# Two VectorE products and eight TensorE products of the RWKV-7 mixer change places

## The chip, the core and the metric

The kernel runs on one core of a Trainium2 chip. The metric is the device time of one execution, in microseconds (us); less is better. The inputs are float32, the sequence is 256 tokens long and the model width is 1024, so nearly all of the time goes into products of large weight matrices with a 1024 x 256 activation.

## What is computed

The program is two blocks one after the other, of two layers each. The first has SwiGLU layers around a token mixer of sparse and latent attention, the second has a recurrent mixer in layer 0 and an RWKV-7 mixer in layer 1, each followed by cross-attention and a squared-ReLU MLP. Only the RWKV-7 mixer is touched. Cut to what matters:

```python
def rwkv7_mixer(x, mu, w_rkv, w0, w1, w2, a0, a1, a2, ...):
    r = (x + xx * mu[0]) @ w_rkv[0]
    k = (x + xx * mu[2]) @ w_rkv[1]
    v = (x + xx * mu[3]) @ w_rkv[2]
    w_log = -softplus(-(w0 + tanh(xw @ w1) @ w2)) - 0.5
    decay = exp(-exp(w_log))
    a = sigmoid(a0 + (xa @ a1) @ a2)
    kk = normalised(k * k_k)                 # per head of 64
    k = k * (1.0 + (a - 1.0) * k_a)
    # scan over t:  state = state * decay + (state @ -kk) (kk * a)' + v k' ;  y = state @ r
    bonus = sum(r * k * r_k, per head) * v
    out = (group_norm(y) * gn_g + gn_b + bonus) * g
    return out @ w_o
```

The scan is done in four chunks of 64 tokens, with products of matrices within a chunk. For that, each operand is first multiplied by a running decay: kk\*a and k by exp(+sum of rates), r by exp(-sum), kk by exp(-sum before this token).

## The kernel before

**Weights.** They stream through a ring of 8 slots of 128 x 1024 float32, filled by SyncE's queue. For a product of full precision each chunk is split in two: ScalarE copies it into its upper half (`weight_upper`, line 2457, four buffers), VectorE subtracts that from the chunk and leaves the lower half in the ring (`weight_lower`, line 1734). TensorE then makes one output tile of 128 rows from one chunk with 24 matmuls (`project`, line 771; every matmul has line 599), and waits for both halves before the first. Which split stands where in an engine's program is set by `due()` and `work_ahead()`: ahead of a wait, the engine first writes down the splits of the chunks that are near enough in TensorE's order. What an engine has in its program, it runs in that order.

**The mixer.** TensorE makes k, then r, then v (`items(1)`, `items(0)`, `items(2)`: eight chunks each), with small products in between. The splits of the eight chunks of v thus lie on VectorE among the elementwise work that prepares the scan, in `delta_mixer` of VectorE (lines 2240 to 2330):

- `decay_sum`: the running sum of the rates, into `xn`. From it ScalarE makes `kt_` = exp(+sum) (line 2912, `exp_minus`), then `exp_plus` = exp(-sum) (line 2913), and later exp(-sum before) in `sg_t` (line 2916).
- `rkr` (line 2279, eight instructions of 128 x 256): r\*k\*r_k into `rkr_t`, which is the tile `xn` again. It therefore waits for ScalarE's last reading of `xn`, the second exponential. This is what the change's title calls a receptance product (r is the receptance).
- `b_scaled` (line 2283, one instruction of 128 x 2048): `bt` = `aa_t` \* `kt_`, the rate product. It reads `kt_` and nothing of `exp_plus`. When it is done GpSimd multiplies `kt_` by k in place, eight instructions of 128 x 256 (`k_scaled`, line 3088).
- `ar[:, 1]` (line 2285) and `ar[:, 0]` (line 2288): r and kk with their decays, 128 x 2048 each.
- the bonus (line 2293): v times the sums per head, four instructions of 128 x 512.

`delta_core` of TensorE (line 1469) comes after the eight chunks of v. It waits until ScalarE has copied the last tile of v out of its bank, transposes v (m = 0: 16 matmuls of line 1485, in banks 0 to 3), makes the sums per head of `rkr` (`same_head("bonus", ...)`, 8 products of 128 x 256 with a mask of ones, banks 4 to 7), then transposes `ar[:, 0]` (m = 1: 128 small matmuls), `bt` and `kt_` (m = 2, 3). Each transposed half is copied out by ScalarE (line 2940) before the banks are used again, since m = 0 to 3 share banks 0 to 3. Then come the products of the chunks (`mats_raw`), which VectorE waits for.

In what follows, "chunk 3 of v" is `("b_w_rkv", 2 * KD + 3)`, counted from 0.

Of the kernel before, what the change touches and what calls it, by code (L numbers as in the profile page):

```python
# [7 lines left out]
ALU = mybir.AluOpType  # L8
# [190 lines left out]
class Ledger:  # L199
# [24 lines left out]
    def of(self, name, key):  # L224

        if self.seen is None:
            return self.sem("first_writing"), 1
        sem, count, taken = self.seen[(name, key)]
        if (name, key) in self.events:
            taken = self.events[(name, key)][2]  # L230
        if not self.fixed:
            self.taken = max(self.taken, taken)
        return self.sem(sem), count


def program(nc, dram, out, seen, stream):

    ctx = ExitStack()
    with ctx:
        led = Ledger(nc, ctx, seen)  # L240
        did, of = led.did, led.of
# [306 lines left out]
        def _(pe):  # L548
# [808 lines left out]
            def same_head(name, src, ready, at=0):  # L1357

                for k in range(KD):
                    b = at + k // 2  # L1360
                    if k % 2 == 0:
                        refill(b)
                    pe.wait_ge(*of(ready, k))
                    mn = mm(cols(b, S, (k % 2) * S), const("same_head"), src[:, k, :], True, True)
                    if k % 2:
                        mn.then_inc(*did("head_spread", (name, k // 2)))
                        readers[b] = [("head_used", (name, k // 2))]
# [100 lines left out]

            def delta_core():

                for k in range(KD):
                    pe.wait_ge(*of("rkv", (2, k)))
                for m, src in enumerate((v_t, ar[:, 0], bt, kt_)):
                    for q in range(QT):
                        b = 2 * (q % 2)
                        refill(b, b + 1)
                        for k in range(KD):
                            if m == 1:
                                for e in range(2):
                                    ts = slice(q * P + e * CH, q * P + (e + 1) * CH)  # L1480
                                    for p in range(2):
                                        mn = mm(bank[eh[p], b + e, k * CH:(k + 1) * CH], src[eh[p], k, ts],
                                                ident[eh[p], eh[p]], True, True)
                            else:
                                mn = nc.tensor.transpose(bank[:, b + k // 4, k % 4 * P:(k % 4 + 1) * P],  # L1485
                                                         src[:, k, q * P:(q + 1) * P], ident)
                        mn.then_inc(*did("tm_raw", (m, q)))
                        readers[b] = readers[b + 1] = [("tm", (m, q))]
                    if m == 0:
                        pe.wait_ge(*of("delta_consts_in", 0))  # L1490
                        same_head("bonus", rkr_t, "rkr", at=4)
                        pe.wait_ge(*of("ar", 0))
                        pe.wait_ge(*of("k_scaled", KD - 1))

# [224 lines left out]
        def _(dve):  # L1719
# [522 lines left out]
            def delta_mixer(i):  # L2242
                dve.wait_ge(*due("normed2", ((i, 0), KD - 1)))
                V.tensor_scalar(xx[:, :, 0:1], xn[:, :, 0:1], -1.0, None, ALU.mult).then_inc(*did("xx", 0))
                for k in range(KD):
                    shifted(4, k)
                dve.wait_ge(*due("xx", 0))
                dve.wait_ge(*due("rkv_raw", (3, KD - 1)))
                shifted_halves(1)
                dve.wait_ge(*due("rkv_raw", (4, KD - 1)))  # L2250
                shifted_halves(0)
                for k in range(KD):
                    dve.wait_ge(*due("xs_lower", (1, k)))
                    shifted(5, k)
                dve.wait_ge(*due("rkv_raw", (1, KD - 1)))
                shifted_halves(2)

                dve.wait_ge(*due("head_root", "kk"))
                step(V.tensor_scalar(stat[:, 0, :], stat[:, 0, :], 1e-12, None, ALU.max))
                step(V.reciprocal(stat[:, 0, :], stat[:, 0, :]))  # L2260
                widen("kk", 0)
                dve.wait_ge(*due("delta_consts_in", 0))
                for k in range(KD):
                    dve.wait_ge(*due("lora_out", (3, k)))
                    V.tensor_tensor_scan(xn[:, k, :], const("within"), sg_t[:, k, :], 0.0, ALU.mult,
                                         ALU.add).then_inc(*did("decay_sum", k))
                for b in range(4):
                    dve.wait_ge(*due("head_spread", ("kk", b)))
                    dve.wait_ge(*due("kk", 2 * b + 1))
                    ks, ps = pair(4 + b)  # L2270
                    ks = slice(2 * b, 2 * b + 2)
                    V.tensor_tensor(kk_t[:, ks, :], kk_t[:, ks, :], ps, ALU.mult).then_inc(
                        *did("head_used", ("kk", b)))
                dve.wait_ge(*due("exp_plus", 0))
                dve.wait_ge(*due("before_sum", KD - 1))
                for k in range(KD):
                    dve.wait_ge(*due("rkv", (0, k)))
                    dve.wait_ge(*due("k_mixed", k))
                    V.scalar_tensor_tensor(rkr_t[:, k, :], r_t[:, k, :], vec("r_k", k), k_t[:, k, :],
                                           ALU.mult, ALU.mult).then_inc(*did("rkr", k))  # L2280
                dve.wait_ge(*due("rkv", (2, 0)))
                dve.wait_ge(*due("kk_a", 3))
                step(V.tensor_tensor(bt, aa_t, kt_, ALU.mult), [("b_scaled", 0)])
                dve.wait_ge(*due("rkv", (2, 2)))
                step(V.tensor_tensor(ar[:, 1], r_t, exp_plus, ALU.mult))
                dve.wait_ge(*due("rkv", (2, 3)))
                dve.wait_ge(*due("exp_before", 0))
                V.scalar_tensor_tensor(ar[:, 0], kk_t, -1.0, sg_t, ALU.mult, ALU.mult).then_inc(*did("ar", 0))
                for b in range(4):
                    dve.wait_ge(*due("head_spread", ("bonus", b)))  # L2290
                    ks, ps = pair(4 + b)
                    ks = slice(2 * b, 2 * b + 2)
                    V.tensor_tensor(bonus[:, ks, :], v_t[:, ks, :], ps, ALU.mult).then_inc(
                        *did("head_used", ("bonus", b)))
                delta_core()

                for b in range(4):
                    dve.wait_ge(*due("head_spread", ("mean", b)))
                    ks, ps = pair(b)
                    V.scalar_tensor_tensor(xn[:, ks, :], ps, -1.0 / RN, xn[:, ks, :], ALU.mult, ALU.add).then_inc(  # L2300
                        *did("head_used", ("mean", b)))
                dve.wait_ge(*due("head_sums", "var"))
                step(V.tensor_scalar(stat[:, 3, :], bank[:, 6, 0:QT * RH], 1.0 / RN, GN_EPS, ALU.mult, ALU.add),
                     [("head_var", 0), ("head_sums_read", "var")])
                dve.wait_ge(*due("head_root", "var"))
                step(V.reciprocal(stat[:, 3, :], stat[:, 3, :]))
                widen("var", 3)
                for b in range(4):
                    dve.wait_ge(*due("head_spread", ("var", b)))
                    ks, ps = pair(b)  # L2310
                    V.tensor_tensor(xn[:, ks, :], xn[:, ks, :], ps, ALU.mult).then_inc(*did("head_used", ("var", b)))
                for k in range(KD):
                    if k % 2 == 0:
                        dve.wait_ge(*due("head_used", ("var", k // 2)))
                    step(V.scalar_tensor_tensor(xn[:, k, :], xn[:, k, :], vec("gn_g", k), bonus[:, k, :],
                                                ALU.mult, ALU.add))
                    V.scalar_tensor_tensor(xn[:, k, :], xn[:, k, :], vec("gn_b", k), g_t[:, k, :],
                                           ALU.add, ALU.mult).then_inc(*did("delta_out", k))
                    for done in [k - 1] * (k > 0) + [k] * (k == KD - 1):
                        lower(xn_hl, done, xn[:, done, :], ("delta_upper", done),  # L2320
                              ("delta_lower", ((i, 0), done)))
# [896 lines left out]
```

## Time and profile before

| what | value |
|---|---|
| median of 3 runs | 2165.87 us |
| lowest, highest run | 2165.18, 2171.82 us |
| the profiled execution: its time | 2166.67 us |
| the profiled execution: first to last instruction (span) | 2164.8 us |
| mean granted TensorE clock | 0.995 of full speed |
| busy: TensorE, VectorE, ScalarE, GpSimd | 97%, 70%, 54%, 17% |

The profile shows for each engine when an instruction starts, how long it takes, how long the engine stood idle before it and which other engine's instruction ended that idle time. PE is TensorE, DVE is VectorE, ACT is ScalarE, POOL is GpSimd. Between the last and the first instruction and the ends of the execution lie 1.9 us. The stage of the change is at 1697 to 1741 us; in it TensorE is idle 1.4 us, 2.7 us and 0.4 us in the stretches 1696.9 to 1707.1, 1707.1 to 1725 and 1725 to 1740.8.

### The profile page before, as it was taken

What the parts mean: (1) busy time and instruction counts of PE and PEld (TensorE: products, weight loads), DVE (VectorE), ACT (ScalarE), POOL (GpSimd) and SP (SyncE); (2) the same over time, 40 slices, a digit from 0 to 9 for tenths busy, and PEclk for the clock granted to TensorE, in tenths of its full rate; (3) what the DMA queues carried; (4) which work ended last, traced back from release to release, by engine and by line L of the source; (5) the groups of instructions that cost most, each with busy time, mean ns of one, the idle gap of its engine ahead of it and who ended that gap; (6) DMA issues with size and microseconds to landing.
All of it is one profiled execution on the core that took longest, in us unless ns stands there. A gap on an engine that the chain in (4) does not pass through costs nothing.

```text
span 2164.8 us, 40536 instructions
## 1 busy us (share of the span) xinstructions
PE 2110.1 (97%) x16664; PEld 1896.5 (88%) x16664; DVE 1522.0 (70%) x2114; ACT 1167.1 (54%) x2030; POOL 375.6 (17%) x357
## 2 busy tenths in 40 slices
PE   8999999999999999999999999999999988999998
PEld 5888989988888889899888998988888878898887
DVE  6897757788779878577776687477568643647753
ACT  4564456665546544576655575465447532446542
POOL 0131022111102110221011002120142640123001
PEclk9999999999999999999999999999999998999999
DMA  8987762567768877625566544355553400434552
GB/s 311 363 297 272 265 251 92 177 240 266 245 229 302 290 250 273 244 92 181 208 217 211 188 166 160 131 176 187 185 163 129 166 4 3 149 127 163 190 184 98
DMA packets 116679, 424.66 MB, mean 196 GB/s; under 512 B 12944, under 2 KB 14736, under 8 KB 115600
## 3 DMA queue, kind: packets, MB, share of 16 engines
q1 hardware_dynamic: 112896, 409.52, 53.9%
q10 hardware_dynamic: 3600, 12.55, 1.6%
q8 instruction: 133, 2.18, 0.4%
q14 instruction: 50, 0.41, 0.1%
HBM read 418.35 MB, written 3.67 MB: 195 GB/s over the span
## 4 chain that ended last, share of the span: by engine, by line
PE 85%; DVE 6%; issue 4%; ACT 3%; POOL 1%; DMA 1%; SPq 0%; POOLq 0%; DVEq 0%; ACTq 0%
PE banks L599 83%; DVE weight_lower L1734 1%; POOL heap L3028 1%; PE banks L1133 1%; DMA weight_ring<-w_ada_dram 1%; PE banks L1554 0%; ACT weight_upper L2457 0%; ACT xn_t L2635 0%; DVE heap L2074 0%; DVE xn_t L1952 0%; DVE xn_t L1955 0%; ACT heap L2668 0%; DVE heap L2140 0%; DVE heap L2161 0%; PE banks L1485 0%
## 5 line engine op out<-in xcount | busy, mean ns | idle before, releaser
L1734 DVE TENSOR_TENSOR weight_lower<-weight_ring,weight_upper 128x1024 fp32r<-128x1024 f32 x580 | 741.5, 1286 | 267.0 <-ACT weight_upper L2457 265.7
L599 PE MATMUL banks<-xn_halves,weight_upper 128*128 128x512 f32 (+1 forms) x3680 | 809.7, 342 | 0.9 <-DVE xn_halves L2057 0.7
L2457 ACT ACTIVATE weight_upper<-weight_ring 128x1024 fp32r<-128x1024 f32 x580 | 608.2, 1054 | 300.5 <-PE banks L599 201.4
L599 PEld LDWEIGHTS banks<-xn_halves,weight_upper 128*128 128x128 f32 x3680 | 619.2, 190 | 64.0 <-issue 1.4
L599 PE MATMUL banks<-xn_halves,weight_lower 128*128 128x256 f32 x2832 | 525.5, 284 | 2.2 <-DVE weight_lower L1734 1.3
L599 PEld LDWEIGHTS banks<-xn_halves,weight_lower 128*128 128x128 f32 x2832 | 436.7, 191 | 25.9 <-DVE weight_lower L1734 2.1
L599 PE MATMUL banks<-hidden,weight_upper 128*128 128x512 f32 x1216 | 312.0, 395 | 0.6 <-DVE heap L2199 0.6
L3028 POOL TENSOR_TENSOR heap<-heap 128x256 f32<-128x256 f32 x120 | 122.0, 1021 | 878.8 <-ACT heap L2752 591.2
L599 PEld LDWEIGHTS banks<-hidden,weight_upper 128*128 128x128 f32 x1216 | 215.6, 188 | 40.0 <-DVE heap L2199 0.7
L1745 DVE CUSTOM_DVE_ANT_0 weight_ring<-weight_ring,c_rows,vecs 128x1024 f32<-128x1024 f32 x140 | 184.7, 1323 | 20.6 <-DMA weight_ring<-w_ada_dram 20.2
L599 PEld LDWEIGHTS banks<-hidden,weight_lower 128*128 128x128 f32 x1216 | 166.7, 188 | 16.2
L599 PE MATMUL banks<-hidden,weight_lower 128*128 128x256 f32 x1216 | 170.4, 279 | 0.0
L3015 POOL TENSOR_TENSOR heap<-heap 128x256 f32<-128x256 f32 x88 | 77.2, 878 | 475.6 <-ACT heap L2567 475.0
L599 PE MATMUL banks<-heap 64*64 64x64 f32 (+8 forms) x2432 | 122.5, 263 | 14.9 <-issue 4.6
L599 PEld LDWEIGHTS banks<-heap 64*64 64x64 f32 (+4 forms) x2432 | 105.5, 149 | 29.7 <-issue 21.3
L599 PE MATMUL banks<-heap,weight_ring 64*64 64x15 f32 (+2 forms) x944 | 109.9, 290 | 1.0 <-DVE heap L2228 0.4
L599 PEld LDWEIGHTS banks<-heap,weight_ring 64*64 64x64 f32 (+2 forms) x944 | 88.1, 160 | 16.2 <-issue 3.0
L2558 ACT ACTIVATE heap<-banks 128x512 f32<-128x512 f32 x88 | 52.2, 594 | 90.9 <-PE banks L599 90.9
L1827 DVE TENSOR_TENSOR heap<-banks,heap 128x512 f32<-128x512 f32 x88 | 60.4, 686 | 29.7 <-ACT heap L2558 29.0
L599 PE MATMUL banks<-weight_ring,heap 128*128 128x128 f32 (+1 forms) x528 | 73.4, 288 | 0.0
L599 PEld LDWEIGHTS banks<-weight_ring,heap 128*128 128x128 f32 x528 | 63.6, 192 | 6.4 <-issue 6.3
L2484 ACT ACTIVATE heap<-x_t 128x256 f32<-128x256 f32 x56 | 22.4, 412 | 84.9 <-DVE x_t L1819 80.3
(311 smaller groups left out, 2404.8 us busy)
## 6 DMA issues: line engine op xcount, KB each, us to landing
weight_ring<-w_ada_dram SPq DMA_DIRECT2D x140, 512.0 KB, 4.5
weight_ring<-ffn_gate_dram SPq DMA_DIRECT2D x88, 512.0 KB, 3.9
weight_ring<-ffn_up_dram SPq DMA_DIRECT2D x88, 512.0 KB, 4.5
weight_ring<-ffn_down_dram SPq DMA_DIRECT2D x88, 512.0 KB, 3.3
weight_ring<-m_w_up_dram SPq DMA_DIRECT2D x64, 512.0 KB, 3.2
weight_ring<-m_w_down_dram SPq DMA_DIRECT2D x64, 512.0 KB, 3.2
weight_ring<-w_in_dram SPq DMA_DIRECT2D x58, 512.0 KB, 4.1
weight_ring<-b_w_rkv_dram SPq DMA_DIRECT2D x24, 512.0 KB, 3.4
```

What stands on the lines that cost most here:

```text
L599: return nc.tensor.matmul(o, w, r, start=first, stop=last)
L1133: mn = nc.tensor.transpose(bank[0:n, 4 + j // 2, c:c + P], scores_of(u)[:, j, k * P:k * P + n], ident)
L1734: V.tensor_tensor(w_lo[:, n % RING, :], ring[:, n % RING, :], w_hi[:, j % SPLITS, :].bitcast(F32), ALU.subtract).then_inc(*did("weight_low ...
L1745: V.tensor_tensor_reduce(w, w, c_rows[:, :], half, vec("b_ada", i), ALU.mult, ALU.add, mod[:, i:i + 1]).then_inc(*did("ada_mod", i, also=[ ...
L1827: V.tensor_tensor(gu[:, f % 4], bank[:, b:b + 2, 0:S], gu[:, f % 4], ALU.add).then_inc(*did("gate_up", (s, f)))
L2457: A.activation(w_hi[:, j % SPLITS, :], ring[:, n % RING, :], ACT.Copy).then_inc(*did("weight_upper", j))
L2484: A.activation(sq[:, k, :], X[:, k, :], ACT.Square).then_inc(*did("squares", (n, k)))
L2558: A.activation(gu[:, f % 4], bank[:, b:b + 2, S:2 * S], ACT.Copy).then_inc(*did("gate_up_half", (s, f)))
L3015: G.tensor_tensor(gu[:, f % 4, 0, :], gu[:, f % 4, 0, :], gu[:, f % 4, 1, :], ALU.mult).then_inc(*did("hidden", (s, f)))
L3028: G.tensor_tensor(acc, acc, sum_tile(n, what, f), ALU.add).then_inc(*did("sum_added", (n, what, f)))
```

## The change

Three things are done. On VectorE the rate product (`b_scaled`) goes ahead of the eight `rkr` products and waits for the first exponential (`exp_minus`) and for GpSimd's `kk_a`, no longer behind `exp_plus`. On TensorE the eight products `same_head("bonus", ...)` go ahead of the transposes of v, and ahead of the wait for ScalarE's copies of v. On VectorE the bonus gets a wait for those copies of its own.

```diff
--- before.py
+++ after.py
@@ -1468,6 +1468,8 @@
 
             def delta_core():
 
+                pe.wait_ge(*of("delta_consts_in", 0))
+                same_head("bonus", rkr_t, "rkr", at=4)
                 for k in range(KD):
                     pe.wait_ge(*of("rkv", (2, k)))
                 for m, src in enumerate((v_t, ar[:, 0], bt, kt_)):
@@ -1487,8 +1489,6 @@
                         mn.then_inc(*did("tm_raw", (m, q)))
                         readers[b] = readers[b + 1] = [("tm", (m, q))]
                     if m == 0:
-                        pe.wait_ge(*of("delta_consts_in", 0))
-                        same_head("bonus", rkr_t, "rkr", at=4)
                         pe.wait_ge(*of("ar", 0))
                         pe.wait_ge(*of("k_scaled", KD - 1))
 
@@ -2271,6 +2271,9 @@
                     ks = slice(2 * b, 2 * b + 2)
                     V.tensor_tensor(kk_t[:, ks, :], kk_t[:, ks, :], ps, ALU.mult).then_inc(
                         *did("head_used", ("kk", b)))
+                dve.wait_ge(*due("exp_minus", 0))
+                dve.wait_ge(*due("kk_a", 3))
+                step(V.tensor_tensor(bt, aa_t, kt_, ALU.mult), [("b_scaled", 0)])
                 dve.wait_ge(*due("exp_plus", 0))
                 dve.wait_ge(*due("before_sum", KD - 1))
                 for k in range(KD):
@@ -2278,9 +2281,6 @@
                     dve.wait_ge(*due("k_mixed", k))
                     V.scalar_tensor_tensor(rkr_t[:, k, :], r_t[:, k, :], vec("r_k", k), k_t[:, k, :],
                                            ALU.mult, ALU.mult).then_inc(*did("rkr", k))
-                dve.wait_ge(*due("rkv", (2, 0)))
-                dve.wait_ge(*due("kk_a", 3))
-                step(V.tensor_tensor(bt, aa_t, kt_, ALU.mult), [("b_scaled", 0)])
                 dve.wait_ge(*due("rkv", (2, 2)))
                 step(V.tensor_tensor(ar[:, 1], r_t, exp_plus, ALU.mult))
                 dve.wait_ge(*due("rkv", (2, 3)))
@@ -2288,6 +2288,7 @@
                 V.scalar_tensor_tensor(ar[:, 0], kk_t, -1.0, sg_t, ALU.mult, ALU.mult).then_inc(*did("ar", 0))
                 for b in range(4):
                     dve.wait_ge(*due("head_spread", ("bonus", b)))
+                    dve.wait_ge(*due("rkv", (2, 2 * b + 1)))
                     ks, ps = pair(4 + b)
                     ks = slice(2 * b, 2 * b + 2)
                     V.tensor_tensor(bonus[:, ks, :], v_t[:, ks, :], ps, ALU.mult).then_inc(
```

VectorE's program at this place, from the last kk product (line 2272) to the bonus. Before ("kk" is also the semaphore of `k_mixed` and `kk_a`, "exp_plus" that of the third exponential too):

```order
L2272 TENSOR_TENSOR spare<-spare,banks 128x512 [waits kk,bank_filled] x4
L1734 TENSOR_TENSOR weight_lower<-weight_ring,weight_upper 128x1024 [waits weight_upper] x2
L2279 SCALAR_TENSOR_TENSOR xn_t<-heap,vecs 128x256 [waits rkv,kk,before_sum,exp_plus]
L2279 SCALAR_TENSOR_TENSOR xn_t<-heap,vecs 128x256 [waits kk,rkv] x7
L1734 TENSOR_TENSOR weight_lower<-weight_ring,weight_upper 128x1024 [waits weight_upper]
L2283 TENSOR_TENSOR heap<-heap 128x2048 [waits kk,rkv]
L1734 TENSOR_TENSOR weight_lower<-weight_ring,weight_upper 128x1024 [waits weight_upper,dve_chain]
L1734 TENSOR_TENSOR weight_lower<-weight_ring,weight_upper 128x1024 [waits weight_upper]
L2285 TENSOR_TENSOR heap<-heap 128x2048 [waits rkv]
L1734 TENSOR_TENSOR weight_lower<-weight_ring,weight_upper 128x1024 [waits weight_upper,dve_chain]
L2288 SCALAR_TENSOR_TENSOR heap<-spare,heap 128x2048 [waits exp_plus,rkv]
L1734 TENSOR_TENSOR weight_lower<-weight_ring,weight_upper 128x1024 [waits weight_upper]
```

and now:

```order
L2272 TENSOR_TENSOR spare<-spare,banks 128x512 [waits kk,bank_filled] x4
L1734 TENSOR_TENSOR weight_lower<-weight_ring,weight_upper 128x1024 [waits weight_upper] x2
L2276 TENSOR_TENSOR heap<-heap 128x2048 [waits kk,exp_minus]
L2282 SCALAR_TENSOR_TENSOR xn_t<-heap,vecs 128x256 [waits rkv,before_sum,kk,exp_plus,dve_chain]
L2282 SCALAR_TENSOR_TENSOR xn_t<-heap,vecs 128x256 [waits kk,rkv] x7
L1734 TENSOR_TENSOR weight_lower<-weight_ring,weight_upper 128x1024 [waits weight_upper] x3
L2285 TENSOR_TENSOR heap<-heap 128x2048 [waits rkv]
L1734 TENSOR_TENSOR weight_lower<-weight_ring,weight_upper 128x1024 [waits weight_upper,dve_chain]
L2288 SCALAR_TENSOR_TENSOR heap<-spare,heap 128x2048 [waits exp_plus,rkv]
L1734 TENSOR_TENSOR weight_lower<-weight_ring,weight_upper 128x1024 [waits weight_upper]
```

The two splits ahead are those up to chunk 2 of v; the first one behind `rkr` is chunk 3, both before and now. Before it stood behind eight small products; now it stands behind the large one and the eight small ones, and the next two splits follow it at once.

TensorE's program behind chunk 7 of v, the difference (`tm` is ScalarE's copy of a transposed half):

```order
-L1485 MATMUL banks<-consts,heap 128x128 [waits rkv]
-L1485 MATMUL banks<-consts,heap 128x128 x7
-L1485 MATMUL banks<-consts,heap 128x128 [waits rkv]
-L1485 MATMUL banks<-consts,heap 128x128 x7
 L599 MATMUL banks<-xn_t,delta_consts 128x256 [waits rkr,head_used,delta_consts_in]
...
+L1487 MATMUL banks<-consts,heap 128x128 [waits rkv]
+L1487 MATMUL banks<-consts,heap 128x128 x7
+L1487 MATMUL banks<-consts,heap 128x128 [waits rkv]
+L1487 MATMUL banks<-consts,heap 128x128 x7
 L599 MATMUL banks<-consts,heap 64x64 [waits tm,k_scaled,ar]
```

The head sums now follow the last product of v directly, and the transposes of v stand directly ahead of those of `ar`. The programs of ScalarE, GpSimd and SyncE are the same as before.

## Rows read from the trace of the kernel before

**Rows 1.** Page, parts 1 and 4: busy time of the engines, and the chain.

```profile
PE 2110.1 (97%) x16664; PEld 1896.5 (88%) x16664; DVE 1522.0 (70%) x2114; ACT 1167.1 (54%) x2030; POOL 375.6 (17%) x357
PE 85%; DVE 6%; issue 4%; ACT 3%; POOL 1%; DMA 1%; SPq 0%; POOLq 0%; DVEq 0%; ACTq 0%
```

**Rows 2.** Timeline of TensorE: start, length, instruction, count, idle time before.

```profile
1705.40 0.28 PE L599 MATMUL banks<-shifted_upper,weight_upper 128*128 128x256 f32 x1
1707.14 0.39 PE L599 MATMUL banks<-shifted_upper,weight_lower 128*128 128x256 f32 x1 [1.46 <-DVE weight_lower L1734]
...
1710.61 0.39 PE L599 MATMUL banks<-shifted_upper,weight_lower 128*128 128x256 f32 x1 [0.37 <-DVE weight_lower L1734]
...
1716.25 0.28 PE L599 MATMUL banks<-shifted_upper,weight_upper 128*128 128x256 f32 x1
...
1721.13 0.39 PE L599 MATMUL banks<-shifted_upper,weight_lower 128*128 128x256 f32 x1 [1.34 <-DVE weight_lower L1734]
...
1723.93 0.27 PE L599 MATMUL banks<-shifted_upper,weight_upper 128*128 128x256 f32 x1
1724.98 1.94 PE L1485 MATMUL banks<-consts,heap 128*128 128x128 f32 x16 [0.78 <-ACT heap L2739]
1726.75 3.62 PE L599 MATMUL banks<-xn_t,delta_consts 128*128 128x256 f32 x16
1730.30 3.95 PE L599 MATMUL banks<-consts,heap 64*64 64x64 f32 x128
```

**Rows 3.** Timeline of VectorE while TensorE makes v.

```profile
1702.70 3.26 DVE L2279 SCALAR_TENSOR_TENSOR xn_t<-heap,vecs 128x256 f32<-128x256 f32 x8 [5.24 <-ACT heap L2913]
1705.87 1.22 DVE L1734 TENSOR_TENSOR weight_lower<-weight_ring,weight_upper 128x1024 fp32r<-128x1024 f32 x1
1707.01 2.29 DVE L2283 TENSOR_TENSOR heap<-heap 128x2048 f32<-128x2048 f32 x1
...
1712.15 2.83 DVE L2285 TENSOR_TENSOR heap<-heap 128x2048 f32<-128x2048 f32 x1
...
1716.58 2.81 DVE L2288 SCALAR_TENSOR_TENSOR heap<-spare,heap 128x2048 f32<-128x2048 f32 x1
1719.32 1.75 DVE L1734 TENSOR_TENSOR weight_lower<-weight_ring,weight_upper 128x1024 fp32r<-128x1024 f32 x1
```

**Rows 4.** Timeline of ScalarE: both exponentials, last copy of v, first transposed halves.

```profile
1698.94 1.92 ACT L2912 ACTIVATE heap<-xn_t 128x2048 f32<-128x2048 f32 x1
1700.77 1.90 ACT L2913 ACTIVATE heap<-xn_t 128x2048 f32<-128x2048 f32 x1
...
1724.24 0.38 ACT L2739 ACTIVATE heap<-banks 128x256 f32<-128x256 f32 x1 [4.03 <-PE banks L599]
1726.08 1.94 ACT L2940 ACTIVATE heap<-banks 128x1024 f32<-128x1024 f32 x2 [1.46 <-PE banks L1485]
```

**Rows 5.** GpSimd's `k_scaled`: timeline, and its line's shortest, middle, longest (ns).

```profile
1709.37 13.69 POOL L3088 TENSOR_TENSOR heap<-heap 128x256 f32<-128x256 f32 x8 [9.51 <-DVE heap L2283]
...
L3088 POOL TENSOR_TENSOR heap<-heap x8: 734/1715/2784, 1709.4 to 1722.3; 128x256 f32<-128x256 f32 x8
```

**Rows 6.** Timelines where small VectorE products meet small GpSimd products.

```profile
1645.40 0.83 DVE L2232 SCALAR_TENSOR_TENSOR heap<-heap,vecs,xn_t 128x256 f32<-128x256 f32 x1
...
1646.91 0.47 DVE L2232 SCALAR_TENSOR_TENSOR heap<-heap,vecs,xn_t 128x256 f32<-128x256 f32 x1
...
1644.13 2.58 POOL L3071 TENSOR_TENSOR spare<-heap,vecs 128x256 f32<-128x256 f32 x3 [17.08 <-ACT heap L2886]
```

**Rows 7.** Gaps of TensorE's timeline; its clock (after POOL's count) in two stretches.

```profile
1803.40 2.73 PE L599 MATMUL banks<-heap 64*64 64x64 f32 x122 [1.84 <-DVE heap L2371]
...
1819.39 3.17 PE L599 MATMUL banks<-heap 64*64 64x64 f32 x160 [2.20 <-DVE spare L2409]
...
1804.00:1808.00 4.00, 3.33 (x124) 3.14 (x119) 0.58 (x1) 0.00 (x0) 0.00 (x0) 0.57 0.01 4
1808.00:1812.00 4.00, 4.00 (x90) 4.00 (x84) 1.86 (x4) 0.00 (x0) 0.00 (x0) 0.57 0.01 4
```

## The prediction, made before the changed kernel ran

> **What bounds the kernel now.** I read the page first: TensorE is busy 97% of the span and makes 85% of the chain [rows 1]. So a change counts only where TensorE waits. Next TensorE's timeline around the change, for gaps. Chunk 2 of v sends its last matmul at 1705.40, chunk 3 its first at 1707.14, and what ended the gap is VectorE's split of chunk 3; chunks 4 and 7 also start late behind a split (0.37 and 1.34 us) [rows 2]. Then VectorE's timeline, for why the splits are late: it stands idle 5.24 us until the second exponential is done, and from 1702.70 to 1721.07 it has no pause [rows 3]. In this stretch VectorE is the bound and TensorE follows. Behind v TensorE waits once more: the last matmul of v starts at 1723.93, the transposes of v only at 1724.98, after ScalarE's copy [rows 2, 4]. Last GpSimd's timeline: from 1709.37 its eight small products run beside VectorE and take 13.69 us, although one alone takes 734 ns [rows 5].
>
> **The bonus ahead of the transposes.** Nothing is added or removed, 8 products and 16 transposes change places. Before: a matmul every 0.12 us puts the end of v at 1724.05, and the transposes of `ar` start at 1730.30, 6.25 us later [rows 2]. Now the head sums start at once: `rkr` is long done and banks 4 to 7 are free. They take 1726.75 to 1730.30, 3.55 us, or 3.2 if 0.3 us of it is a pause ahead of `ar` and not work [rows 2]. ScalarE's last copy of v (0.38 us) is hidden under them. But a cover is lost: before, ScalarE copied the transposed halves out while the head sums ran, 1726.08 to 1728.02 [rows 4]. Now `ar` comes next in the same banks. The first half is ready for ScalarE 1726.08 - 1724.98 = 1.10 us after the transposes begin, its copy takes half of 1.94 and a bit, 1.02, and a wake-up some 0.15: `ar` can start 2.3 us after the transposes of v, which themselves take 1.8. So now 3.2 to 3.55 + 2.3 = 5.5 to 5.85, a gain of 0.4 to 0.75 us; I take 0.6. The bonus on VectorE moves with the head sums; TensorE's chunk products need its banks only some 8 us later, so it stays hidden, and its added waits are for copies made before.
>
> **The rate product first.** The first exponential ends at 1698.94 + 1.92 = 1700.86, and `kk_a` is done by then: GpSimd has been idle for 9.51 us at 1709.37, so since 1699.86 [rows 4, 5]. The large product takes 2.29 us [rows 3], 1700.89 to 1703.18; the second exponential is over at 1702.67 and costs nothing more. VectorE so begins 1.8 us earlier. `rkr` can start at 1703.21, alone for 3.26 us, to 1706.47 [rows 3].
>
> But it is not alone. `b_scaled` is what GpSimd waits for, so its eight products now start at 1703.2 beside `rkr`, not at 1709.37. What that costs is in the rows. Two products of the same form, lines 2283 and 2285, take 2.29 without GpSimd and 2.83 beside it; a split takes 1.22 without and 1.75 beside: about 0.53 us for each VectorE instruction, whether long or short [rows 3]. GpSimd's middle time is 1715 ns, the length of a split and a half of its own work; its longest, 2784, is a large product and the same half [rows 5]. The two engines take turns, one instruction each. Before, the turns fell to five long instructions, and GpSimd's last two ran when VectorE had finished. Eight instructions of `rkr` give GpSimd eight turns in a row. For small instructions there is another place: beside GpSimd's line 3071 a product of 128 x 256 takes 0.83, right after it 0.47, so 0.36 for each turn, and GpSimd makes three in 2.58 us [rows 6]. Line 3071 has a small second operand, line 3088 has not, so I take 0.41 between 0.36 and 0.53. Seven turns within `rkr`: 7 x 0.41 = 2.9 us, to 1709.35. The split of chunk 3 then takes 1.22 and the eighth turn, 0.45: it ends at 1710.95, where it ended at 1707.09. Chunk 3 starts at 1711.0, 3.9 us later than now; with 0.36 at 1710.6, with 0.53 at 1711.95.
>
> The Trainium skill, page "SBUF — State Buffer", section "Who interferes with whom", speaks against the change: a VectorE instruction with two inputs in SBUF and a GpSimd instruction that reads SBUF exclude each other, and the later one is blocked until the other has ended. The trace agrees on the turns, not on the whole length: by the rule a turn would cost the 734 ns of one GpSimd product, the rows show 0.36 to 0.54; by 734 the split of chunk 3 would end near 1713.5 and the sum below would be 2.5 us larger.
>
> Behind that VectorE has time. GpSimd is done near 1710, the splits of chunks 4 and 5 follow at once (1713.3), then line 2285 (2.3), a split (1.2), line 2288 (2.3) and the last split (1.2): 1720.2 or so, and ScalarE's half of chunk 7 needs only chunk 3 to be used. TensorE has become the bound. A chunk takes 2.92 us behind a gap (1721.13 to 1724.05), and two take 5.76 (1710.61 to 1716.37), so 2.83 each further one [rows 2]. From 1711.0, 2.92 + 4 x 2.83 = 14.2 gives 1725.2 as the end of v, against 1724.05: **1.1 us later** (0.8 to 2.1). Before, the waits were spread over several gaps; now there is one.
>
> **The clock.** One gap from 1705.7 to 1711.0 is 5.3 us of a still TensorE, and in the middle of the kernel the trace has nothing like it. Its longest gaps are 1.84 and 2.20 us. Just after the first, the granted clock was 0.57 over the 8 us from 1804 to 1812; with two levels, 1 and one half, that is 8 x 0.43 / 0.5 = 6.9 us at 1.2 GHz; it was back at 2.4 after [rows 7]. After 2.20 us it did not fall. A gap more than twice as long I expect to bring it down. Then 6.9 us less what of it lies in the gap are worked at half speed: 6.9 / 2 = 3.4 us at most, 1.6 if half of it is in the gap. I take 2.4, with 0.8 and 3.4 as ends. The Trainium skill, page "TensorE: Matmul & The Clock Gate", section "HAM oscillation — how this bites in real kernels", says that an engine which waits between groups of matmuls goes on at the lower clock; the row at 1804 agrees, that at 1819.39 does not.
>
> **The sum.** +1.1 - 0.6 + 2.4 = +2.9 us. The profiled execution (2166.67, of it 2164.8 span) would become 2169.6; it was 0.8 above the median of the three runs, so for the median I say 2165.87 + 2.9 = **2168.8 us**. With the ends: +0.8 + 0.8 - 0.75 = +0.9 to +2.1 + 3.4 - 0.4 = +5.1, that is 2166.7 to 2171.0.
>
> **Rivals.**
> 1. The turns cost as said, the clock stays at 2.4 GHz: +1.1 - 0.6 = +0.5, 2166.4 (2165.9 to 2167.6). For it: 2.20 us without a fall [rows 7]. Against: the new gap is 2.4 times the longest in the trace. 0.17.
> 2. GpSimd does not get between the small products: they are sent too fast after each other. Then `rkr` ends at 1706.5, the split of chunk 3 with one turn at 1708.1, TensorE starts at 1708.15 and v ends at 1722.35: -1.7, with the bonus -2.3, **2163.6**. For it: `rkr` has a pitch of only 0.4 us. Against: the 0.83 of a product as small [rows 6]. 0.15.
> 3. Slower beyond doubt: the clock falls and stays low while the five chunks run. It decides from 12 us of work at 1.2 GHz on (6 us lost, +0.5 from the turns and the bonus, against a bound of 6.5); the full five chunks would cost 14.2 more, 2180.6. The longest fall that I cite is 6.9 us, so 0.04.
> That the change does not do what it says is ruled out by the order of the programs, which I have read.
>
> **How the numbers follow.** The forecast has 0.60, the rivals 0.17, 0.15 and 0.04; 0.04 is left for a fall of the clock elsewhere that comes or goes with the new phase, either way. A measurement of this kernel can tell about 0.3% from no change, 6.5 us: faster is below 2159.4, slower above 2172.4. Forecast and first two rivals lie within; slower gets 0.05, faster 0.02, the rest is 0.93. The range goes from rival 2 with the ends of its terms, 2163.3, to the upper end of the forecast and half a microsecond, 2171.5.
>
> **What would show it.** Right: line 3088 starts near 1703.3 and takes less than 9 us in all; `rkr` takes 5.7 to 7 us for eight, not 3.3; one gap of TensorE of about 5 us ahead of chunk 3, ended by the split, and none ahead of chunks 4 to 7; a clock under 1 between 1705 and 1720; head sums straight behind v, and a gap of 0.3 to 0.6 us ahead of the transposes of `ar`, ended by ScalarE. Wrong: `rkr` in 3.3 us beside a busy GpSimd (rival 2); a clock of 1.00 throughout (rival 1); the second exponential or `kk_a` later than the first, as the start of the large product after 1701.

## The result, and the profile after

| what | before | after |
|---|---|---|
| median, 20 runs each | 2167.26 us | 2171.83 us |
| ratio of the comparable runs, 95% interval | | 1.0016 [1.0009, 1.0024] |
| profiled execution, its span | 2166.67, 2164.8 us | 2172.24, 2170.4 us |
| granted clock | 0.995 | 0.993 |
| first exponential to first transpose of `ar` | 31.36 us | 34.75 us |

The change makes the kernel slower by 3.5 us (2.0 to 5.2), which counts as no change by the 0.3% of the prediction. The predicted 2168.8 us lies 3.0 below the median, the range of 2163.3 to 2171.5 misses it by 0.3; against the kernel before, +2.9 had been forecast and +3.5 was measured. The highest of the 20 runs, 2321.45 us, was a disturbed one and is left out of the ratio.

The two traces differ ahead of the change too: the first exponential starts at 1700.72 us and not at 1698.94, although the programs are the same up to there; in the kernels below it starts anywhere from 1697.58 to 1702.16. So the reader should not compare times of day but lengths. The measure in all that follows is the **stage**: from the start of the first exponential (ScalarE) to the first transpose of `ar` (TensorE). Before: 1730.30 - 1698.94 = 31.36 [rows 2, 4]. After: 1735.47 - 1700.72 = 34.75. The change cost 3.39 us there; of the 5.6 us of longer span, 1.78 lie ahead of the stage and 0.4 behind it.

Busy times of the kernel after, page part 1. They hardly differ from [rows 1]; nothing was added or removed:

```profile
PE 2109.5 (97%) x16664; PEld 1898.1 (87%) x16664; DVE 1523.9 (70%) x2114; ACT 1168.1 (54%) x2030; POOL 372.4 (17%) x357
```

VectorE's timeline after, which answers to [rows 3] (start, length, instruction, count, idle time before):

```profile
1702.67 2.29 DVE L2276 TENSOR_TENSOR heap<-heap 128x2048 f32<-128x2048 f32 x1 [3.47 <-ACT heap L2913]
1705.00 7.15 DVE L2282 SCALAR_TENSOR_TENSOR xn_t<-heap,vecs 128x256 f32<-128x256 f32 x8
1712.07 3.48 DVE L1734 TENSOR_TENSOR weight_lower<-weight_ring,weight_upper 128x1024 fp32r<-128x1024 f32 x3
1715.48 2.28 DVE L2285 TENSOR_TENSOR heap<-heap 128x2048 f32<-128x2048 f32 x1
```

The rate product starts as soon as the first exponential ends (1700.72 + 1.92). Then the eight `rkr` take 7.15 us where they took 3.26. All later instructions run at their length without GpSimd: splits of 1.2, large products of 2.3. GpSimd's timeline, then its line and `rkr`'s (shortest, middle, longest in ns), which answer to [rows 5]:

```profile
1705.04 6.83 POOL L3089 TENSOR_TENSOR heap<-heap 128x256 f32<-128x256 f32 x8 [3.43 <-DVE heap L2276]
...
L3089 POOL TENSOR_TENSOR heap<-heap x8: 735/906/927, 1705.0 to 1711.0; 128x256 f32<-128x256 f32 x8
...
L2282 DVE SCALAR_TENSOR_TENSOR xn_t<-heap,vecs x8: 939/945/1062, 1705.0 to 1711.2; 128x256 f32<-128x256 f32 x8
```

Eight instructions of each engine stand in the same 7 us, each of some 0.93 us: one for one. TensorE's timeline, which answers to [rows 2]:

```profile
1713.34 0.58 PE L599 MATMUL banks<-shifted_upper,weight_lower 128*128 128x256 f32 x1 [5.96 <-DVE weight_lower L1734]
...
1729.67 3.62 PE L599 MATMUL banks<-xn_t,delta_consts 128*128 128x256 f32 x16
1733.12 1.91 PE L1487 MATMUL banks<-consts,heap 128*128 128x128 f32 x16
1735.47 3.95 PE L599 MATMUL banks<-consts,heap 64*64 64x64 f32 x128 [0.44 <-ACT heap L2941]
```

One gap of 5.96 us stands ahead of chunk 3, ended by its split, and no gap ahead of chunks 4 to 7 ([rows 2] had 0.37 and 1.34 there). The first matmul behind it takes 0.58, not 0.39, because the clock has fallen. Windows of TensorE (stretch; busy times and counts of PE, PEld, DVE, ACT, POOL; granted clock; DMA share, GB/s):

```profile
1708.00:1712.00 4.00, 0.00 (x0) 0.00 (x0) 4.00 (x5) 2.99 (x5) 3.87 (x5) 0.93 0.40 131
1712.00:1716.00 4.00, 2.66 (x12) 2.66 (x13) 4.00 (x5) 0.00 (x0) 0.00 (x0) 0.50 0.00 0
1716.00:1720.00 4.00, 4.00 (x28) 4.00 (x27) 3.90 (x3) 1.33 (x2) 0.00 (x0) 0.72 0.12 26
```

Missing clock over the three windows: 4 x (0.07 + 0.50 + 0.28) = 3.4 us of full speed, so 6.8 us at the lower of the two levels. It ends near 1718.2, and TensorE worked from 1713.34 on: 4.9 us at half speed, 2.4 lost. That is an upper end: at the lower level a matmul starts every 0.213 us (19 steps from 1713.94 to 1717.99), at full speed every 0.117, and by this the 4.9 us lost 4.9 x (1 - 0.117 / 0.213) = 2.2.

### The profile page after: what moved, and what is told of

Same layout as the page of the kernel before. It is cut to its first block, busy times and chain, and to the rows that moved or that the text cites. A ratio compares the mean times of both kernels' runs of the same rounds, so it can differ in the third digit from the quotient of the medians.

```text
span 2170.4 us, 40539 instructions
## 1 busy us (share of the span) xinstructions
PE 2109.5 (97%) x16664; PEld 1898.1 (87%) x16664; DVE 1523.9 (70%) x2114; ACT 1168.1 (54%) x2030; POOL 372.4 (17%) x357
## 3 DMA queue, kind: packets, MB, share of 16 engines
q8 instruction: 133, 2.18, 0.4%
## 4 chain that ended last, share of the span: by engine, by line
PE 84%; DVE 7%; issue 4%; ACT 3%; POOL 1%; DMA 1%; SPq 0%; DVEq 0%; POOLq 0%; ACTq 0%
PE banks L599 82%; DVE weight_lower L1734 2%; POOL heap L3029 1%; PE banks L1133 1%; DMA weight_ring<-w_ada_dram 1%; PE banks L1554 0%; DMA weight_ring<-ffn_gate_dram 0%; DVE weight_ring L1745 0%; ACT xn_t L2636 0%; ACT weight_upper L2458 0%; DVE heap L2074 0%; DVE xn_t L2282 0%; DVE xn_t L1952 0%; DVE xn_t L1955 0%; ACT heap L2669 0%
```

## The experiments

The theory, A: the two engines take turns wherever both have something to do. Pulling the rate product ahead puts all eight GpSimd products beside the eight `rkr`, ahead of the split that TensorE waits for; this makes the gap, and the gap brings the clock down. Rivals, B: something else delays `rkr` (its waits, or the change of the order itself); or the clock has nothing to do with the gap. Ratios are against the kernel before on the same chip, with the 95% interval. Diffs are against the kernel after, but for "before, GpSimd late", whose diff is against the kernel before; lines left out of a diff are marked by three dots. Each stage and gap is read from one trace. Two traces with the same order and the same gap, after and "waits ahead of the loop", have stages that differ by 0.20, so a tenth or two of a stage is not a result.

| kernel | ratio, interval | stage, us | against before | gap ahead of chunk 3 |
|---|---|---|---|---|
| before | | 31.36 | | 1.46 |
| after | 1.0016 [1.0009, 1.0024] | 34.75 | +3.39 | 5.96 |
| bonus only | 1.0001 [0.9989, 1.0014] | 30.90 | -0.46 | 1.54 |
| rate product only | 1.0015 [1.0004, 1.0026] | 35.38 | +4.02 | 5.89 |
| GpSimd behind `rkr` | 0.9985 [0.9975, 0.9995] | 28.77 | -2.59 | 1.99 |
| gap filled | 0.9998 [0.9987, 1.0010] | 32.57 | +1.21 | filled, 0.55 left |
| waits ahead of the loop | 1.0012 [1.0003, 1.0021] | 34.95 | +3.59 | 5.96 |
| one GpSimd product | 1.0019 [1.0006, 1.0033] | 35.11 | +3.75 | 6.48 |
| GpSimd after first `rkr` | 1.0015 [1.0006, 1.0024] | 34.28 | +2.92 | 5.46 |
| before, GpSimd late | 0.9994 [0.9981, 1.0007] | 29.24 | -2.12 | 1.46 |
| splits first | 0.9980 [0.9968, 0.9992] | 26.52 | -4.84 | none |

**The two halves apart.** First the bonus without the rate product, then the rate product without the bonus.

```diff
-                dve.wait_ge(*due("exp_minus", 0))
-                dve.wait_ge(*due("kk_a", 3))
-                step(V.tensor_tensor(bt, aa_t, kt_, ALU.mult), [("b_scaled", 0)])
...
+                dve.wait_ge(*due("rkv", (2, 0)))
+                dve.wait_ge(*due("kk_a", 3))
+                step(V.tensor_tensor(bt, aa_t, kt_, ALU.mult), [("b_scaled", 0)])
```

> Only the bonus part of the change: head sums ahead of the transposes of v, VectorE in the order of before. The stage is measured from the start of the first exponential to the first transpose of ar (before 31.4 us, after 34.7 us). Theory (turns with GpSimd and the clock make the loss, the bonus is a small gain): TensorE's gaps ahead of chunks 3, 4, 6 and 7 of v stay as before, no fall of the clock there, and the stage is 0.4 to 0.6 us shorter than before, about 30.9. Rival (the move of the head sums is what costs, since ScalarE's copies lost their cover): a gap of over 1.5 us ahead of the transposes of ar and a stage longer than 31.4.

```diff
-                pe.wait_ge(*of("delta_consts_in", 0))
-                same_head("bonus", rkr_t, "rkr", at=4)
...
                     if m == 0:
+                        pe.wait_ge(*of("delta_consts_in", 0))
+                        same_head("bonus", rkr_t, "rkr", at=4)
...
-                    dve.wait_ge(*due("rkv", (2, 2 * b + 1)))
```

> Only the rate product ahead of rkr; TensorE in the order of before. Theory: the eight rkr take about 7.15 us, one gap of 5 to 6 us ahead of chunk 3, the clock falls, and the stage is 0.4 to 0.6 us longer than that of the whole change: 35.1 to 35.3 us, 3.8 above before. Rival (the two parts only cost together): a stage near 31.4.

With the bonus alone VectorE and the gaps ahead of chunks 3, 4 and 7 are as before, and the stage is 0.46 us shorter. TensorE's timeline with the bonus alone: the head sums directly behind v, and the gap that ScalarE's copy now ends.

```profile
1727.26 3.62 PE L599 MATMUL banks<-xn_t,delta_consts 128*128 128x256 f32 x16
...
1733.06 3.95 PE L599 MATMUL banks<-consts,heap 64*64 64x64 f32 x128 [0.44 <-ACT heap L2941]
```

With the rate product alone, `rkr` and the gap are those of after:

```profile
1706.37 7.17 DVE L2282 SCALAR_TENSOR_TENSOR xn_t<-heap,vecs 128x256 f32<-128x256 f32 x8
...
1714.73 0.58 PE L599 MATMUL banks<-shifted_upper,weight_lower 128*128 128x256 f32 x1 [5.89 <-DVE weight_lower L1734]
```

So the loss is the rate product's (+4.02). The bonus gives 0.46 back in the order of before and 0.63 beside the rate product (35.38 - 34.75); the sum by the first, +3.56, meets the +3.39 of both together within the scatter.

**GpSimd kept back until `rkr` is done.** The order of all engines is that of after; GpSimd alone gets one more wait.

```diff
                     pool.wait_ge(*of("b_scaled", 0))
+                    pool.wait_ge(*of("rkr", KD - 1))
```

> The whole change, but GpSimd's k_scaled waits for the last rkr as well. VectorE's order is that of the changed kernel. Theory (the loss is GpSimd's turns between the small products): rkr is back to 3.3 us for eight, the gap ahead of chunk 3 is about 2.1 us and not 6, the turns fall to four or five long instructions, one gap of about 1 us ahead of chunk 7, and the stage is about 30 us: 4.7 less than after, 1.5 less than before. Rival (the order on VectorE itself is what costs, a split behind a large product and eight small ones): the gap ahead of chunk 3 stays over 4 us and the stage over 33.

```profile
1705.40 3.26 DVE L2282 SCALAR_TENSOR_TENSOR xn_t<-heap,vecs 128x256 f32<-128x256 f32 x8
1708.57 3.49 DVE L1734 TENSOR_TENSOR weight_lower<-weight_ring,weight_upper 128x1024 fp32r<-128x1024 f32 x3
...
1709.85 0.39 PE L599 MATMUL banks<-shifted_upper,weight_lower 128*128 128x256 f32 x1 [1.99 <-DVE weight_lower L1734]
```

These are VectorE's timeline and TensorE's. `rkr` is back at its 3.26 us, the gap at 1.99, and chunk 3's first matmul has its 0.39 of full clock. The order alone therefore does no harm; GpSimd's company does. The stage is 2.59 us shorter than before, more than the 1.5 expected, and the trace shows why: GpSimd did not get its turns between the splits that follow. GpSimd's timeline and its first instruction:

```profile
1708.80 14.96 POOL L3090 TENSOR_TENSOR heap<-heap 128x256 f32<-128x256 f32 x8 [6.83 <-DVE xn_t L2282]
...
L3090 POOL TENSOR_TENSOR heap<-heap x1: 6064/6064/6064, 1708.8 to 1708.8; 128x256 f32<-128x256 f32 x1
```

It starts at 1708.80 and ends at 1714.86, past three splits and a large product which all run at full speed, and only during the next split (1.65 us) are there turns again. That contradicts theory A in its plain form: the engines don't take turns everywhere. Two reasons were tried, below.

**The gap filled with work.** TensorE multiplies the identity with itself 24 times (48 matmuls in the trace) ahead of chunk 3, into bank 7; these results are not used, and the computation stays whole.

```diff
                 for f, (name, n, done, readers_of) in enumerate(items(2)):
+                    if f == 3:
+                        hold(7, 24)
```

> The whole change, with 24 idle matmuls of 128 x 128 (about 5.6 us) on TensorE in the gap ahead of chunk 3; their results are not used. They end before the split of chunk 3 does. Theory (2.4 us of the loss are the fall of the clock after the still stretch): the clock stays at 2.4 GHz in the chunks of v, and the stage is 2.4 us shorter than after, 32.3 us. Rival (the gap alone costs, the low clock is hidden behind VectorE): the stage stays at 34.7.

TensorE's timeline, and two windows (columns as above):

```profile
1708.14 5.52 PE L599 MATMUL banks<-consts 128*128 128x128 f32 x48
...
1714.21 0.39 PE L599 MATMUL banks<-shifted_upper,weight_lower 128*128 128x256 f32 x1 [0.55 <-DVE weight_lower L1736]
...
1708.00:1712.00 4.00, 4.00 (x38) 4.00 (x37) 4.00 (x5) 3.82 (x5) 4.00 (x6) 1.00 0.41 140
1712.00:1716.00 4.00, 3.45 (x30) 3.25 (x30) 4.00 (x5) 0.00 (x0) 0.74 (x1) 1.00 0.01 4
```

VectorE is as slow as in the kernel after (`rkr` 7.18 us) and chunk 3 starts as late, 12.65 us after the first exponential against 12.62. But the first matmul has its 0.39, the clock stays at 1.00 where it was 0.93 and 0.50, and the stage is 34.75 - 32.57 = 2.18 us shorter. This is what the clock cost: the still TensorE brought it down, since the same stretch filled with matmuls does not. The Trainium skill, page "TensorE: Matmul & The Clock Gate", section "HAM oscillation — how this bites in real kernels", says that an engine which waits between groups of matmuls goes on at the lower clock; this pair of runs agrees.

**Why did GpSimd get no turn?** First: do the waits inside the `rkr` loop open the door for it? They are moved ahead of the loop.

```diff
+                dve.wait_ge(*due("rkv", (0, KD - 1)))
+                dve.wait_ge(*due("k_mixed", KD - 1))
                 for k in range(KD):
-                    dve.wait_ge(*due("rkv", (0, k)))
-                    dve.wait_ge(*due("k_mixed", k))
```

> The whole change, with the two waits that stand ahead of each of the eight rkr products (a tile of r, a tile of k) made once ahead of all eight; both events are long past then, so nothing starts earlier or later for them. In the run with GpSimd late, GpSimd waited 6.06 us through three splits in a row and a large product, and got no turn between them. Theory A (turns fall between any two VectorE instructions with two inputs in SBUF): rkr still takes 7.15 us and the stage 34.7. Theory B (GpSimd gets in only where VectorE's next instruction is held up, if only by a wait that is already met): rkr takes 3.3 us although GpSimd wants to run, the gap ahead of chunk 3 is about 2 us, and the stage is 28.8 us as with GpSimd late.

`rkr` takes 7.16 us and the stage 34.95, so taking the waits away does not keep GpSimd out. Second: is GpSimd shut out when it comes while VectorE is already in its run? It is made to wait for the first `rkr`.

```diff
                     pool.wait_ge(*of("b_scaled", 0))
+                    pool.wait_ge(*of("rkr", 0))
```

> The whole change, but GpSimd's k_scaled waits for the first rkr product too, so GpSimd becomes ready some 0.5 us later, in the middle of VectorE's stream. Theory A (it gets its turn between any two VectorE instructions): rkr takes 6.5 to 7.2 us, stage 34 to 34.8. Theory B (turns fall to GpSimd only once it has come in at a pause of VectorE, as it does 0.04 us behind the rate product; when it asks in the middle of a stream, it is kept out until VectorE next pauses, which is behind ar[:, 1]): rkr takes 3.3 to 3.8 us, GpSimd's first product lasts 8 us or more, the gap ahead of chunk 3 is about 2 us and the stage 28.8.

VectorE's timeline, then GpSimd's:

```profile
1705.56 6.12 DVE L2282 SCALAR_TENSOR_TENSOR xn_t<-heap,vecs 128x256 f32<-128x256 f32 x8
1711.60 4.55 DVE L1734 TENSOR_TENSOR weight_lower<-weight_ring,weight_upper 128x1024 fp32r<-128x1024 f32 x3
...
1706.19 7.74 POOL L3090 TENSOR_TENSOR heap<-heap 128x256 f32<-128x256 f32 x8 [4.00 <-DVE xn_t L2282]
```

GpSimd comes during the second `rkr`, and from the third on there are turns again; the last two of the eight move into the splits (4.55 us for three, not 3.48). So neither reason holds beside `rkr`, and the 6.06 us stay **open**. What these two runs do not try is a GpSimd that comes in the middle of a split: with the wait for all of `rkr` it came 0.23 us after the start of one (1708.80, 1708.57). In the kernel before it came 0.04 us after the start of one and got its turn right behind it, as its first product's 1.78 us and VectorE's timeline there show:

```profile
1709.33 2.90 DVE L1734 TENSOR_TENSOR weight_lower<-weight_ring,weight_upper 128x1024 fp32r<-128x1024 f32 x2
...
L3088 POOL TENSOR_TENSOR heap<-heap x1: 1776/1776/1776, 1709.4 to 1709.4; 128x256 f32<-128x256 f32 x1
```

**What is a turn?** GpSimd's eight products become one of 128 x 2048. If a turn has a fixed price, only one is paid; if GpSimd holds VectorE off for as long as it moves data, the whole length is.

```diff
-                    for k in range(KD):
-                        G.tensor_tensor(kt_[:, k, :], kt_[:, k, :], k_t[:, k, :], ALU.mult).then_inc(
-                            *did("k_scaled", k))
+                    G.tensor_tensor(kt_, kt_, k_t, ALU.mult).then_inc(*did("k_scaled", KD - 1))
```

> The whole change, with GpSimd's eight k_scaled products of 128 x 256 as one of 128 x 2048. If a turn has a fixed price, VectorE loses some 0.55 us once: rkr takes 3.8 us and the stage is about 29. If a turn lasts as long as GpSimd's instruction reads, one rkr product is held for about 5 us, rkr takes 8 to 9 us and the stage is 35 or more.

GpSimd's timeline, VectorE's, then `rkr`'s shortest, middle and longest:

```profile
1706.17 4.58 POOL L3088 TENSOR_TENSOR heap<-heap 128x2048 f32<-128x2048 f32 x1 [3.41 <-DVE heap L2276]
...
1706.13 7.67 DVE L2282 SCALAR_TENSOR_TENSOR xn_t<-heap,vecs 128x256 f32<-128x256 f32 x8
...
L2282 DVE SCALAR_TENSOR_TENSOR xn_t<-heap,vecs x8: 473/473/4902, 1706.1 to 1713.3; 128x256 f32<-128x256 f32 x8
```

Seven `rkr` take 0.47 us and one takes 4.90: it stood through the whole GpSimd instruction. So a turn has no fixed price; it grows with GpSimd's work. The one large product costs VectorE 7.67 - 3.26 = 4.41 us of its 4.58. The eight small ones cost 7.15 - 3.26 = 3.89 in the kernel after, 0.49 each of their 0.735. That the rest of a small product's time is start and end, which run beside VectorE, fits both numbers but is argued, not shown. The Trainium skill, page "SBUF — State Buffer", section "Who interferes with whom", says that the later of the two instructions is blocked until the other has ended. The 4.90 us agree that one is blocked whole, but not on which: by the profile that `rkr` started 0.04 us ahead of GpSimd's product (1706.13, 1706.17). For a small product the page prices 0.735, and the rows show 0.49. Nor does it tell of the 6.06 us: there GpSimd was kept out by three more instructions after the one that it had met.

**The kernel before with GpSimd kept back.** Against the kernel before:

```diff
                     pool.wait_ge(*of("b_scaled", 0))
+                    pool.wait_ge(*of("ar", 0))
```

> The kernel before with one edit: GpSimd's k_scaled waits for ar[:, 0], the last of VectorE's large products, as well as for b_scaled. TensorE needs k_scaled only behind the head sums. Theory (the turns already cost time in the kernel before): the splits and large products of VectorE are back to 1.22 and 2.29 us, the gaps ahead of chunks 6 and 7 vanish, that ahead of chunk 3 (1.46) and chunk 4 stay, v ends 2.0 us earlier and the stage is about 29.3 us instead of 31.4. Rival (GpSimd's late start is paid back behind v): a wait of TensorE for k_scaled ahead of ar, and a stage of 31 or more.

In this order too the turns fell ahead of splits that TensorE waits for: without them splits take 1.22 and large products 2.29, the late starts of chunks 4 to 7 shrink to one of 0.39, and the stage is 2.12 us shorter. Over the whole kernel this is within the measurement (0.9981 to 1.0007). GpSimd's work then lies behind, where nobody but the transposes of `kt_` asks for it:

```profile
1716.14 6.45 POOL L3089 TENSOR_TENSOR heap<-heap 128x256 f32<-128x256 f32 x8 [17.70 <-DVE heap L2288]
```

**A better order.** If turns are paid anyway, what matters is what stands behind them. Here the rate product stays first, and every split goes ahead of the `rkr` that it does not need: two splits, two `rkr`, two splits, four `rkr`, one split, two `rkr`. `ar[:, 1]` and `ar[:, 0]` follow. TensorE's program is that of after. (`split_upto(f)` writes the splits up to chunk f, `rates(a, b)` the `rkr` products a to b - 1; VectorE's wait for the end of the rate product, which `step` makes, goes with it.)

```diff
...
-                step(V.tensor_tensor(bt, aa_t, kt_, ALU.mult), [("b_scaled", 0)])
+                V.tensor_tensor(bt, aa_t, kt_, ALU.mult).then_inc(*did("b_scaled", 0))
+                split_upto(4)
...
-                dve.wait_ge(*due("rkv", (2, 2)))
+                rates(0, 2)
+                split_upto(6)
+                rates(2, 6)
+                split_upto(7)
+                rates(6, KD)
                 step(V.tensor_tensor(ar[:, 1], r_t, exp_plus, ALU.mult))
-                dve.wait_ge(*due("rkv", (2, 3)))
```

> The whole change, with VectorE's work put in the order of TensorE's needs: rate product, splits of chunks 3 and 4, two rkr, splits of chunks 5 and 6, four rkr, split of chunk 7, two rkr, then ar[:, 1] and ar[:, 0]. Theory (TensorE waits only for the splits; the elementwise products have 5 us to spare behind v): no gap over 0.6 us ahead of chunks 3 to 7, turns as they come, no fall of the clock, v ends some 4.3 us earlier than before, and the stage is about 26.6 us: 4.7 less than before. Rival (VectorE's sum is the bound whatever the order): gaps move to chunk 7 or ahead of the head sums, and the stage stays at 29 or more.

VectorE's timeline, GpSimd's and a window of all engines (columns as above):

```profile
1702.39 3.12 DVE L1734 TENSOR_TENSOR weight_lower<-weight_ring,weight_upper 128x1024 fp32r<-128x1024 f32 x2 [0.47 <-ACT weight_upper L2467]
1705.44 1.85 DVE L2281 SCALAR_TENSOR_TENSOR xn_t<-heap,vecs 128x256 f32<-128x256 f32 x2
1707.21 3.44 DVE L1734 TENSOR_TENSOR weight_lower<-weight_ring,weight_upper 128x1024 fp32r<-128x1024 f32 x2
1710.58 2.63 DVE L2281 SCALAR_TENSOR_TENSOR xn_t<-heap,vecs 128x256 f32<-128x256 f32 x4
...
1702.01 10.13 POOL L3098 TENSOR_TENSOR heap<-heap 128x256 f32<-128x256 f32 x8 [3.18 <-DVE heap L2286]
...
1704.00:1708.00 4.00, 4.00 (x36) 4.00 (x35) 4.00 (x4) 4.00 (x6) 4.00 (x5) 1.00 0.43 150
1708.00:1712.00 4.00, 4.00 (x36) 4.00 (x35) 4.00 (x4) 1.57 (x3) 4.00 (x3) 1.00 0.62 184
```

The turns are there (pairs of splits of 3.12 and 3.44 where two alone take 2.36; the first of GpSimd's eight products runs alone), yet TensorE has no gap from chunk 3 to the end of v: busy 4.00 of 4.00, clock 1.00. The stage takes 26.52 us, the kernel 2163.77 against 2168.23 in the same comparison, ratio 0.9980 [0.9968, 0.9992]. It is faster than both kernels, by 4.3 us (1.7 to 6.9) than the one before.

## Why the prediction was nearly right

The likeliest case came true, with its mechanism in each step; one term was too small, and the median fell 0.3 us outside the range. The bonus was put 0.14 too high and the clock 0.22 too high: the second error took back part of the first term's 0.57, which is luck.

- **The rate product's start**: forecast at once behind the first exponential, with no wait for `kk_a`. It is so, 0.03 us behind it.
- **The turns beside `rkr`**: the mis-sized step. Forecast seven turns of 0.41 beside `rkr` and the eighth, 0.45, in the split: 3.3 us in all, `rkr` at 6.1 to 6.2. Measured eight turns, all beside `rkr`, 7.15 - 3.26 = 3.89 us, 0.49 for each. The 7.15 also lie outside the 5.7 to 7 that the prediction named as the sign of being right. "Line 3071 has a small second operand, line 3088 has not, so I take 0.41 between 0.36 and 0.53": the reason given spoke for the upper end, and the choice went near the lower. The measured 0.49 lies nearer the 0.53 of VectorE's long instructions [rows 3]; the prediction read that equality ("whether long or short") from the rows and did not follow it. The one-product run shows what the price hangs on: GpSimd's work, not a fixed fee for each turn.
- **Chunk 3 and the end of v**: chunk 3 starts 0.56 us later than forecast (1711.56 once 1.78 is taken off, against 1711.0), after a gap of 5.96, not 5.3. So the first term is 1.1 + 0.56 = 1.7, inside its ends of 0.8 and 2.1. With the gap filled it comes out of a run: +1.21 = 1.67 - 0.46.
- **VectorE has time behind it**: right. No gap ahead of chunks 4 to 7.
- **The bonus**: forecast 0.6 of 0.4 to 0.75, measured 0.46, with the gap of 0.44 ahead of the transposes of `ar` ended by ScalarE, as said.
- **The clock**: forecast a fall of 6.9 us that costs 2.4. It fell for 6.8 us and cost 2.4 by the windows, 2.2 by the distance of the matmuls and 2.18 by the run with the gap filled. That the length of one fall, after a gap of 1.84 us, held here too was not to be known from one case, and the forecast split of it between gap and work was a guess.
- **The sum**: 1.67 - 0.46 + 2.18 = 3.39, the stage's +3.39, where 2.9 was forecast. The terms meet it by construction, since 1.67 and 2.18 both come from the run with the gap filled; the check on the first is the later start of chunk 3, which gives 1.7 on its own. The level to which it was added, the median of three runs, was also low: 2165.87, where 20 runs give 2167.26. This makes up 1.4 of the 3.0 us between 2168.8 and 2171.83, the three terms 0.5, and the rest is within what the medians of the kernel before scatter by (2167.26 to 2169.28 in four comparisons).
- **The rivals**: the clock that stays was refuted for this kernel and is what the filled gap shows. GpSimd that gets no turn was refuted for `rkr`; but such a shut-out does exist, as the run with GpSimd behind `rkr` has it for 6.06 us, in a place where this change does not go.

## What to carry to other kernels

When an instruction is pulled ahead, look at whom it releases: here it let GpSimd run beside the very instructions on which the next weight split, and so TensorE, was waiting, and VectorE began 1.8 us earlier, and still the split came 4.4 us later. Where VectorE and GpSimd both run products of two tiles in SBUF, as here, count most of GpSimd's own time as lost to VectorE (0.49 of 0.735 us for a small product, 4.41 of 4.58 for a large one), and place what TensorE waits for ahead of what it does not; with the splits first the turns left TensorE no gap. And the long wait of TensorE cost clock on top, which the four short ones of the kernel before (1.46, 0.37, 0.19 and 1.34 us) did not.

## What the runs showed of the hardware

- One VectorE product of 0.47 us stood for 4.90 us beside one GpSimd product of 4.58 us; eight GpSimd products of 0.735 us each cost VectorE 3.89 us, 0.49 each.
- A GpSimd product of 0.735 us once took 6.06 us behind three splits and a large product of VectorE that ran at full speed. It came 0.23 us after the start of the first of them. Neither waits inside a loop nor coming in the middle of a run of short products explains it; why is open.
- In this stage gaps of TensorE of 5.46 to 6.48 us (five kernels) brought its clock to the lower level, for 6.8 us in the kernel after; gaps of 1.99 us and less did not, nor did 5.52 us of unused matmuls with a gap of 0.55. The length of the gap alone does not decide it: later in the kernel before, the clock was at 0.57 after a gap of 1.84 us [rows 7].
